# Eight page loads of 1 MB among the weights, queries ahead of the fourth gate piece, and a later norm of the key latents

## What was changed

The pages load in eight transfers of 1 MB, each behind a piece named in PAGES_AT; two transfers share a semaphore. q0 and q1 stand ahead of g3. VectorE takes the forward rotation of group 3 ahead of the scan of group 2, takes the low parts of cq0 and cq1 with it, and turns the queries' rotary part ahead of g4; the norm and turning of the key latents come after the queries on TensorE.

```diff
-PIECES = ["cq0", "cq1", "g0", "g1", "g2", "g3", "q0", "q1", "g4", "glu", "g5", "ukt", "a0", "a1", ...
+PIECES = ["cq0", "cq1", "g0", "g1", "g2", "q0", "q1", "g3", "g4", "glu", "g5", "ukt", "a0", "a1", ...
-UNIT_AT = {"cq1": 1, "g2": 0, "g4": 2, "a0": 3}
+PAGES_AT = {"cq1": 2, "q1": 3, "g3": 0, "g4": 1, "g5": 4, "ukt": 5, "a0": 6, "a1": 7}
+LOADS = len(PAGES_AT)
...
-                load(kv[:, UNIT * v:UNIT * (v + 1), :], kv_here[:, UNIT * v:UNIT * (v + 1), :], sem["kv_in%d" % v])
+                load(kv[:, n * v:n * (v + 1), :], kv_here[:, n * v:n * (v + 1), :], sem["kv_in%d" % (v // 2)])
...
-            if PIECES[i] == "g2":
+            if PIECES[i] == "g4":
                 sp.wait_ge(S.trig_done, 1)
...
ScalarE
         hi("cq0")
-        magnitudes(3)
         hi("cq1")
         hi("g0")
         root(N_KV, KV_LORA)
+        magnitudes(3)
...
-        hi("g3")
         act.wait_ge(S.y_pe, UC)
...
-        gate_tanh(1)
+        hi("g3")
         hi("g4")
         act.wait_ge(S.direct_used, 2)
...
+        gate_tanh(1)
         hi("g5")
...
VectorE
         tile_out("v1")
+        forward(3)
+        lo("cq0")
+        tile_out("r")
+        lo("cq1")
         scan(2)
         backward(2)
-        lo("cq0")
         sum_out(2)
-        forward(3)
         sum_in(3)
-        tile_out("r")
-        lo("cq1")
+        lo("g0")
         scan(3)
         backward(3)
         sum_out(3)
-        lo("g0")
+        lo("g1", of=[0])
...
         lo("g3")
-        dve.wait_ge(S.turn_pe, 1)
-        nc.vector.tensor_copy(ckv_tok..., e[:, 0:2, :]).then_inc(S.ckvt_done, 1)
-        dve.wait_ge(S.cqt_done, QC)
-        nc.vector.tensor_copy(v_new..., e[0:DEC_SEQ, 2, 256:256 + KV_LORA]).then_inc(S.vnew_done, 1)
-        lo("g4")
         dve.wait_ge(S.direct_used, 2)
...
         ins.then_inc(S.q_rope, 1)
+        lo("g4")
+        dve.wait_ge(S.kvturn_pe, 1)
+        nc.vector.tensor_copy(ckv_tok..., e[:, 0:2, :]).then_inc(S.ckvt_done, 1)
+        nc.vector.tensor_copy(v_new..., e[0:DEC_SEQ, 2, 256:256 + KV_LORA]).then_inc(S.vnew_done, 1)
         lo("g5")
...
TensorE
         outputs(0)
+        outputs(1)
+        gate_piece(0)
         rotated_keys()
-        gate_piece(0, of=[0])
-        outputs(1)
-        gate_piece(0, of=[1])
         outputs(2)
-        gate_piece(1)
+        gate_piece(1, of=[0])
         outputs(3)
-        gate_piece(2)
-        gate_piece(3, of=[0])
-        ... (waits for kvn_done, krope_done, cqn_done; transposes of ckv, then of cqn)
-        gate_piece(3, of=[1])
+        gate_piece(1, of=[1])
+        ... (waits for cqn_done; transposes of cqn)
+        gate_piece(2)
...
         (queries: q0, q1)
+        gate_piece(3)
+        turned_latents()
         gate_piece(4)
...
         for v in range(UNITS):
-            pe.wait_ge(sem["kv_in%d" % v], 16)
+            pe.wait_ge(sem["kv_in%d" % v], 32)
```

More of the change, by code:

```diff
@@ L79 @@
 DIRECT = ("q0", "q1", "glu", "ukt", "uv")
-PIECES = ["cq0", "cq1", "g0", "g1", "g2", "g3", "q0", "q1", "g4", "glu", "g5", "ukt", "a0", "a1", "g6", "g7", "uv", "b0", "b1",
+PIECES = ["cq0", "cq1", "g0", "g1", "g2", "q0", "q1", "g3", "g4", "glu", "g5", "ukt", "a0", "a1", "g6", "g7", "uv", "b0", "b1",
           "o0", "o2", "o1", "o3", "gu0", "gu1"]
@@ L343, in build @@
                  lay_done w_state bs_done wt_pe w_done setup_pe cp_done kmat_done
-                 xo_done own_root own_inv htok_pe htok_done ktrig_done krot_pe krope_done kvn_done
+                 xo_done own_root own_inv htok_pe htok_done ktrig_done kvturn_pe krot_pe krope_done kvn_done
                  x_pe fwd_done in_done rot_done bwd_done h_done y_pe z_done ns_done
@@ L452, in _ @@
             piece(i)
-            if PIECES[i] in UNIT_AT:
-                v = UNIT_AT[PIECES[i]]
-                if v == 1:
+            if PIECES[i] in PAGES_AT:
+                v, n = PAGES_AT[PIECES[i]], N_PAGES // LOADS
+                if v == 2:
                     sp.wait_ge(S.x_pe, UC)
@@ L458, in _ @@
                     sp.wait_ge(S.bwd_done, UC)
-                if v == 2:
+                if v == 4:
                     sp.wait_ge(S.y_pe, UC)
-                if v == 3:
+                if v == LOADS - 1:
                     sp.wait_ge(S.kvn_done, LC)
-                load(kv[:, UNIT * v:UNIT * (v + 1), :], kv_here[:, UNIT * v:UNIT * (v + 1), :], sem["kv_in%d" % v])
-                if v == UNITS - 1:
+                load(kv[:, n * v:n * (v + 1), :], kv_here[:, n * v:n * (v + 1), :], sem["kv_in%d" % (v // 2)])
+                if v == LOADS - 1:
                     load(kr[:, :, :], kr_here, S.kr_in)
-            if PIECES[i] == "g2":
+            if PIECES[i] == "g4":
                 sp.wait_ge(S.trig_done, 1)
@@ L1114, in forward @@
             dve.wait_ge(S.x_pe, c + 1)
+            if c >= 1:
+                dve.wait_ge(S.in_done, c)
             j = slice(4 * c, 4 * c + 4)
@@ L1228, in _ @@
         nc.vector.tensor_scalar(cqn[0:T, :], bank(6)[0:T, 0:Q_LORA], own_rms[0:T, 1:2], own_rms[0:T, 5:6], ALU.mult, ALU.mult).then_inc(S.cqn_done, 1)
-        lo("g1")
+        lo("g1", of=[1])
         lo("g2")
@@ L1238, in _ @@
         lo("g3")
-        dve.wait_ge(S.turn_pe, 1)
-        nc.vector.tensor_copy(ckv_tok[:, :, :].rearrange("p (b k) n -> p b (k n)", b=2), e[:, 0:2, :]).then_inc(S.ckvt_done, 1)
-        dve.wait_ge(S.cqt_done, QC)
-        nc.vector.tensor_copy(v_new[0:DEC_SEQ, :], e[0:DEC_SEQ, 2, 256:256 + KV_LORA]).then_inc(S.vnew_done, 1)
-        lo("g4")
         dve.wait_ge(S.direct_used, 2)
@@ L1253, in _ @@
         ins.then_inc(S.q_rope, 1)
+        lo("g4")
+        dve.wait_ge(S.kvturn_pe, 1)
+        nc.vector.tensor_copy(ckv_tok[:, :, :].rearrange("p (b k) n -> p b (k n)", b=2), e[:, 0:2, :]).then_inc(S.ckvt_done, 1)
+        nc.vector.tensor_copy(v_new[0:DEC_SEQ, :], e[0:DEC_SEQ, 2, 256:256 + KV_LORA]).then_inc(S.vnew_done, 1)
         lo("g5")
@@ L1614, in _ @@
         outputs(0)
+        outputs(1)
+        gate_piece(0)
         rotated_keys()
-        gate_piece(0, of=[0])
-        outputs(1)
-        gate_piece(0, of=[1])
         outputs(2)
-        gate_piece(1)
+        gate_piece(1, of=[0])
         outputs(3)
-        gate_piece(2)
-        gate_piece(3, of=[0])
-        pe.wait_ge(S.kvn_done, LC)
-        pe.wait_ge(S.krope_done, 1)
+        gate_piece(1, of=[1])
         pe.wait_ge(S.cqn_done, 1)
[L1628 to L1632, removed]
         for c in range(QC):
@@ L1635, in _, with turned_latents @@
         ins.then_inc(S.turn_pe, 1)
-        gate_piece(3, of=[1])
+        gate_piece(2)
+        def turned_latents():
+            pe.wait_ge(S.kvn_done, LC)
+            pe.wait_ge(S.q_rope, 1)
+            pe.wait_ge(S.qn_done, 1)
+            for k in range(4):
+                for c in range(LC):
+                    nc.tensor.transpose(e[:, k // 2, (k % 2) * KV_LORA + c * P:(k % 2) * KV_LORA + (c + 1) * P], ckv[:, c, k * P:(k + 1) * P], ident[:, :])
+            for c in range(LC):
+                ins = nc.tensor.transpose(e[0:DEC_SEQ, 2, 256 + c * P:256 + (c + 1) * P], ckv[:, c, SEQ:SEQ + DEC_SEQ], ident[:, :])
+            ins.then_inc(S.kvturn_pe, 1)
         def direct(name):
@@ L1644, in _ @@
         pe.wait_ge(S.cqt_done, QC)
-        pe.wait_ge(S.ckvt_done, 1)
+        pe.wait_ge(S.krope_done, 1)
         for b in range(2):
@@ L1661, in _ @@
         gate_piece(5)
-        pe.wait_ge(S.q_rope, 1)
-        pe.wait_ge(S.qn_done, 1)
+        pe.wait_ge(S.ckvt_done, 1)
         pe.wait_ge(S.vnew_done, 1)
```

## What the kernel has to compute

```python
proj = u @ p['w_in']
a_in, c_q, c_kv, k_r, g_a, g_b = jnp.split(proj, SPLITS, axis=-1)
ys, hT_re, hT_im = _s5(a_in, h0_re, h0_im, ...)          # complex scan over the tokens
z = jax.nn.gelu(ys)
y_a = (z * jax.nn.sigmoid(z @ p['w_glu'] + p['b_glu'])) @ p['w_a_out']
ckv = _rms(c_kv, p['g_kv'])                               # key latents
krope = _apply_rope(k_r, cos, sin)
q = jnp.einsum('blc,chd->blhd', _rms(c_q, p['g_q']), p['w_uq'])
q_lat = jnp.einsum('blhd,chd->blhc', q_nope, p['w_uk'])
o_lat = _mla_attend_prompt(...)  # or _mla_attend_sample(...), over 32 cached pages of 128 tokens
y_b = jnp.einsum('blhc,chd->blhd', o_lat, p['w_uv']).reshape(bsz, L, MLA_HEADS * V_DIM) @ p['w_b_out']
merged = jax.nn.sigmoid(g_a) * y_a + jax.nn.sigmoid(g_b) * y_b
return merged @ p['w_out'], ckv, krope, hT_re, hT_im
```

## Baseline

| what | before |
|---|---|
| time, median of 3 runs | 708.34 us (708.15 to 710.43) |
| time of the profiled execution | 706.84 us |
| its span, slowest core (core 2) | 705.0 us |
| spans of the eight cores | 692.8 to 705.0 us |
| TensorE busy | 660.2 us (94%) |
| VectorE busy | 402.8 us (57%) |
| ScalarE busy | 293.5 us (42%) |
| DMA | 127.13 MB, mean 180 GB/s |

### One profiled run, no edit

One profiled execution on the slowest core, in us unless ns is written; L12 is line 12 of the kernel. 1 busy time (PEld: TensorE's weight loads), 2 busy tenths in 40 slices (PEclk: granted clock), 3 DMA queues, 4 the chain that ended last, 5 costly groups with the idle time before them and its releaser, 6 DMA issues. The chain is left out here.

```text
span 705.0 us, 12156 instructions; the slowest of 8 cores (692.8 to 705.0 us)
## 1 busy us (share of the span) xinstructions
PE 660.2 (94%) x5134; PEld 569.5 (81%) x5134; DVE 402.8 (57%) x559; ACT 293.5 (42%) x442; POOL 195.5 (28%) x240
## 2 busy tenths in 40 slices
PE   3999999999999999999999999978889989899996
PEld 3899999999989999999999999945754466455553
DVE  3833266233388533365333686996336357888786
ACT  3633242232221233212232659543244346877674
POOL 0022119975594255679021230030000000000000
PEclk9999999999999999999999999989859999999998
DMA  8532233279954378533321432099995049999991
GB/s 242 182 120 75 69 98 121 90 197 288 225 187 124 116 218 268 146 111 97 95 70 46 120 120 92 19 298 327 286 320 205 1 156 316 349 343 345 330 371 29
DMA packets 29917, 127.13 MB, mean 180 GB/s; under 512 B 5020, under 2 KB 5532, under 8 KB 22888
## 3 DMA queue, kind: packets, MB, share of 16 engines
q1 hardware_dynamic: 26312, 115.31, 51.7%
q0 software_dynamic: 2816, 8.92, 4.1%
q10 hardware_dynamic: 736, 2.15, 1.1%
HBM read 117.05 MB, written 9.30 MB: 179 GB/s over the span
## 5 line engine op out<-in xcount | busy, mean ns | idle before, releaser
L938 DVE TENSOR_TENSOR w_lo<-raw,w_hi 128x1024 fp32r<-128x1024 f32 (+2 forms) x81 | 93.5, 1155 | 172.5 <-ACT w_hi L496 172.3
L1431 PE MATMUL d<-x_hi,w_hi 128*128 128x260 f32 x784 | 160.2, 286 | 12.5 <-DVE w_lo L1049 8.2
L1431 PE MATMUL d<-x_hi,w_lo 128*128 128x260 f32 x784 | 158.8, 284 | 0.0
L1431 PE MATMUL d<-x_lo,w_hi 128*128 128x260 f32 x784 | 158.5, 284 | 0.0
L496 ACT CAST w_hi<-raw 128x1024 fp32r<-128x1024 f32 (+2 forms) x82 | 77.0, 939 | 154.7 <-PE d L1431 154.6
L1189 DVE TENSOR_TENSOR p_lo<-ring,p_hi 128x1024 fp32r<-128x1024 f32 (+1 forms) x102 | 120.2, 1220 | 33.9 <-ACT p_hi L628 33.4
L1431 PEld LDWEIGHTS d<-x_hi,w_hi 128*128 128x128 f32 x784 | 121.9, 190 | 13.8 <-DVE w_lo L1049 8.2
L628 ACT CAST p_hi<-ring 128x1024 fp32r<-128x1024 f32 (+1 forms) x102 | 100.5, 1037 | 51.0 <-DMA ring<-w_g 25.5
L1431 PEld LDWEIGHTS d<-x_hi,w_lo 128*128 128x128 f32 x784 | 121.8, 190 | 0.0
L1431 PEld LDWEIGHTS d<-x_lo,w_hi 128*128 128x128 f32 x784 | 121.6, 190 | 0.0
L1431 PE MATMUL d<-hid_hi,w_hi 128*128 128x260 f32 x352 | 72.0, 286 | 3.5 <-DVE w_lo L938 2.6
(11 more groups left out here) (350 smaller groups left out, 895.6 us busy)
## 6 DMA issues: line engine op xcount, KB each, us to landing
ring<-w_gu SPq DMA_DIRECT2D x22, 1024.0 KB, 17.6
raw<-w_gu SPq DMA_DIRECT2D x43, 512.0 KB, 3.9
ring<-w_d SPq DMA_DIRECT2D x11, 1024.0 KB, 17.1
raw<-w_d SPq DMA_DIRECT2D x24, 384.0 KB, 3.9
kv_here<-stage SPq DMA_DIRECT2D x16, 512.0 KB, 4.3
kv<-kv_here SPq DMA_DIRECT2D x4, 2048.0 KB, 14.8
ring<-w_g SPq DMA_DIRECT2D x8, 1024.0 KB, 16.3
ring<-w_o SPq DMA_DIRECT2D x4, 1024.0 KB, 10.8
```

The costliest lines, as they stand in the source:

```text
L938: nc.vector.tensor_tensor(w_lo[:, s % 2, 0:n, :], raw[:, s % NRAW, 0:n, :], w_hi[:, s % 2, 0:n, :].bitcast(FP), ALU.subtract).then_inc(S.l ...
L1431: ins = mm(out[:, b, :], w[:, pos, k, :], x[:, k, b * HALF:(b + 1) * HALF], start=k == 0 and x is xh and w is w_hi, stop=k == nk - 1 and w ...
```

## A guess before measuring

From about 456 to 545 us, the mixing stage's weights and pages come through the DMA queue in issue order and engines wait for single pieces; 6.4 us (queue) + 4.6 us (clock) = 11 off 708.3, so 697.5 us, between 689.5 and 704.5.

## Measured

Faster: a run takes 0.89% less time than it did.

| what | before | after |
|---|---|---|
| time, median of 4 runs | 708.25 us (708.14 to 710.43) | 702.29 us (701.92 to 703.34) |
| time of the profiled execution | 706.84 us | 701.92 us |
| its span, slowest core | 705.0 us (core 2) | 699.8 us (core 1) |
| spans of the eight cores | 692.8 to 705.0 us | 693.1 to 699.8 us |
| TensorE busy | 660.2 us | 656.1 us |

The ratio is 0.9911 with a 95% interval of 0.9889 to 0.9933: faster by 6.0 us, where 11 were forecast. Executions in which the cores of one die ran at a lower clock, and so took longer, are left out of every time in this document.

A forecast was written before the change was run, and what follows sets the result against it.

The forecast's parts named there:

- 2 MB less ahead of g5 are 6.4 us: Mixing stage, DMA queue: 2 MB less ahead of the sixth gate piece and glu, 6.4 us at 326 GB/s.
- The query product can begin some 10 us sooner: Mixing stage, TensorE: the query product, at 495.3 us before, begins some 10 us sooner, filling the wait for g3.
- The sum: 6.4 + 4.6 = 11 us: Whole kernel: 6.4 us from the DMA queue plus 4.6 us from the clock, 11 us off 708.3 us.
- 4 to 5 us back from the clock: Mixing stage: with TensorE better fed, its clock, 0.50 in 510 to 520 us before, gives 4 to 5 us back.
- What follows keeps its length: After the value product on the pages: the rest keeps about 134 us, so the end moves with that product.
- The strongest way to the other side: Mixing stage: latents' norm and turning, behind the queries, delay g4 and glu; clock stays low, 711 us; slower given 0.06.

## Afterwards

### Why only half of the forecast gain came

**What made the 6.0 us.** The page loads' new places made it: two megabytes less stand ahead of the glu weights and of the sixth gate piece (g5). With the page loads alone changed and every engine's order as before, the kernel took 0.9923 of its time before (0.9893 to 0.9954); the whole change 0.9911 (0.9889 to 0.9933). With the page loads put back into their old places, still as eight of 1 MB, and the new engine order kept, it took 1.0031 (1.0010 to 1.0051).

**"2 MB less ahead of g5 are 6.4 us."** This held, and more: over the eight cores the cast of g5 began at 499.8 us instead of 508.4. The queue stayed full, with a DMA share of 0.96 to 0.98 on every core in 456 to 532 us of the changed kernel, so what stands ahead of a transfer largely sets when it lands. The Trainium skill, DMA: Bandwidth & Descriptors, section "Queues, rings and completion order", says that each DMA engine takes its descriptors in ring order; the 8.6 us here agree.

**"The query product can begin some 10 us sooner."** It began at 488.1 instead of 495.3 us on the slowest cores, 7.2 us, but this brought nothing to the end: the kernel with the old engine order and only the page loads changed was as fast. What TensorE did sooner it waited for later.

**"The sum: 6.4 + 4.6 = 11 us."** This is the step that failed. It carried the gains on to the end, though the next weight to be split, a0 of the S5 branch, had 15.25 MB ahead of it in both kernels, counted from the first page load. The cast of a0 began at 513.3 us before and 512.3 us after, on the mean of the cores. So the wait moved from g5 to a0 (8.35 us of ScalarE on the slowest core), and because ScalarE and VectorE split a0 ahead of copying the latent queries, TensorE began a0 only 4.4 us sooner. On the slowest cores g5 came 10.7 us sooner and TensorE began a0 7.0 us sooner; that this lies near the forecast 6.4 us is luck, as more was gained at g5 and part of it lost at a0. With two page parts moved to behind a0 TensorE no longer waited there on any core, and the kernel took 698.64 us, against 700.95 for the changed kernel on the same chip (the intervals against the kernel before overlap; five of six times lie below all of the changed kernel's). No kernel came to 11 us: the largest gain was 8.6 us, from 706.96 to 698.34, with six of the eight page parts behind the weights.

**"4 to 5 us back from the clock."** This came in part and did not reach the end. TensorE was busy for 653.9 us instead of 657.0 with the same matmuls, on the mean of the cores, but it then waited 1.9 to 6.1 us at a0. The mean granted clock in 505 to 525 us was 0.69 before and 0.71 after: in the changed kernel TensorE waited 2.30 us for ukt, the attention's first weight, fell to 0.50, and did the latent queries in 7.07 us. The prediction also took the low clock to last until 540 us; before, on the slowest core, it was 0.50 in 525 to 530 and 0.96 in 530 to 535 us. With six of the eight page parts behind the weights the waits up to a0 were gone, the clock was 0.88 in 505 to 525 us and the latent queries took 3.79 us, but that kernel took only 2.6 us less than the changed one: 2.3 to 5.2 us of waiting turned up at g6, the next gate piece, behind all the pages. Up to g6 20.75 MB have to land in any order, and in that kernel ScalarE did not begin g6 before 529 to 535 us. Part of this wait may come from a queue that ran dry: its share in 485 to 500 us was 0.69 to 0.92 there, where the changed kernel has 0.99 to 1.01, as fewer page loads stood ahead of g5, which can't be issued before its ring buffer is free. No run separates the two.

**"What follows keeps its length."** Nearly: from the page value product to the end the slowest core took 134.8 us before and 136.7 us after, so of the 7.1 us that the product came sooner, 5.2 reached the span. On the mean of the cores it was 133.8 us before and 135.7 after, but 134.1 in a second profile of the changed kernel, so most of the loss belongs to the execution and not to the change.

**The strongest way to the other side**, the latents' norm holding up g4 and glu, did not happen: TensorE went through g4 and glu without a wait of a microsecond on all eight cores. A new wait came elsewhere, 4.6 to 6.3 us of idle TensorE on all cores at about 470 us. It cost nothing that the time shows: the kernel with the old engine order and the new page places does not have it and took 701.38 us, 0.9923, and TensorE began a0 at the same time there (516.4 against 516.6 us). No run took the idle time alone away.

### What to carry to other kernels

When a transfer queue is full for a whole stage, list for each piece that an engine waits for the bytes ahead of it, before and after: moving loads gains what the first piece that has not moved allows, and the first piece behind all of them has to wait for them all. Loads that need no free buffer keep the queue full while others wait for theirs; moved too far back, they leave it dry. Look at the engines' program order too, for a wait on a late piece also holds up work queued behind it that has no need of it. An engine made ready sooner gains nothing while the next transfer has not landed.

### What the hardware showed that was not expected

TensorE stopped for 4.6 to 6.3 us, two matmuls from the end of a run of 64, on all eight cores, and went on without any releaser. In the kernel before it stood at most 1.6 us there or nearby. The stop goes with the order of TensorE's work, in which two runs of 96 short matmuls now stand back to back: every kernel with this order has it (4.6 to 6.8 us), with the page loads in four different arrangements, and the kernel with the old order and the new page places stood 1.9 us at most. In the trace a transfer of 0.02 MB on the queue named "instruction" is seen 2 to 3 us before TensorE goes on, on all eight cores: on the slowest in 471.0 to 471.5 us, with the first matmul at 473.65. The DMA queues in 470 to 472 us on that core (packets, MB, share of 16 engines):

```profile
q1 hardware_dynamic: 81, 0.56, 88.1%
q8 instruction: 1, 0.02, 3.5%
```

That fits a wait for instructions that come through the same DMA engines as the loads, at a moment when these are full; no run took the loads away there, so it is not shown. The Trainium skill, Runtime: NRT & Kernel Launch, section "Instruction fetch mechanics", says that an engine's sequencer fetches its program in 16 KiB blocks through a DMA queue of its own and that crossing a block is mostly hidden; the block's size agrees with the 0.02 MB, and hidden it was not here, if that is what it is.
